# The causal mask moved from a VectorE reduction to a TensorE matmul, with the units in another order

## The chip, the cores and the metric

The kernel runs on one core of a Trainium2 chip. The metric is the device time of one execution in microseconds, as the median of several executions. In the traces PE is TensorE's matmuls, PEld its weight loads, DVE is VectorE, ACT is ScalarE, POOL is GpSimd and SP is the queue that issues the DMAs.

## The reference, cut to what matters

One layer: x of 512 tokens by 1024 channels is normalised, multiplied by an input matrix, and goes into three groups: a gated linear recurrence, "native sparse attention" (NSA, 8 query heads, 2 key heads) and "forgetting attention" (FOX, 8 heads with their own keys). The three outputs are gated, concatenated, multiplied by an output matrix and added to x. What matters here is the softmax of the attentions. With 512 tokens all 8 blocks of 64 keys are selected and the window holds all keys, so that the selected and the window branch of NSA are both plain causal attention, as FOX is with a bias for each key:

```
s = einsum('bqhd,bshd->bhqs', q, k) * ATTN_SCALE  (+ c_q - c_k for FOX)
mask = s_pos[None, :] <= t[:, None]
p = safe_softmax(s, mask)        # where(mask, s, -1e30); exp(s - max); / sum
o = einsum('bhqs,bshd->bqhd', p, v)
```

## The kernel before, in words

The work runs in stages: projections (PE, 512 columns wide, with each operand split in a high and a low part of type float32r, so three matmuls for each product), then the attention of NSA, more projections, the attention of FOX, the last projections and the output product.

An attention stage is a software pipeline over *units*. A unit is one head and one query tile t of 128 rows; it needs the keys 0 to (t+1)*128, so its scores are 128 to 512 columns wide. Eight units (two heads by four tiles) make a *pair*. NSA has 8 pairs (four pairs of heads, two branches) with 64 units; FOX has 4 pairs with 32 units. Within a pair the order of the tiles is `TILES = (1, 2, 0, 0, 3, 1, 2, 3)`, and the heads alternate.

Each engine runs the same loop over steps s, each in its own program order (`steps`, L381), and they are tied by semaphores:

- PE, `unit_scores(s)` (L1216): waits until the exponential of unit s-4 is done (`S_RING` = 4 score banks), then two matmuls with the queries as weights against the high and the low part of the keys (L1232, L1233); FOX has a third, of bf16, for the key bias ahead of them (L1231).
- DVE (L981 to L990): one custom instruction reads the scores in their bank and the row `mask_row`, writes the negated and masked scores back in the bank and makes the negative row maximum. `mask_row` is 512 columns: 384 zeros and the causal triangle of 128, of which the last n are taken. A second small record reads the accumulator out (L987 has both).
- ACT, `unit_exp(s)` (L624): exponential from the bank to `probs` with a row sum; the score is negated, so its scale is -1 (L634).
- DVE: reciprocal of the row sums of two units together (L1003).
- POOL: scales the probabilities by the reciprocal and the gate (L481).
- PE, `unit_transpose(s - T_LAG)` (L1235), five steps later: t+1 transposes of 128x128 (L1241), in one of two banks; it waits until the copy of the unit two earlier is done.
- The copy of the transposed tile to `pT`: by ACT for the tiles 2 and 3 (L644), by DVE for the tiles 0 and 1 (L996); `copied_by_act` (L354) decides it.
- PE, `pair_values` (L1244): the product with the values, key tile by key tile (L1260). `V_LAG` = 7 and `VISITS` place it: key tile 0 at step 15 after the first unit of its pair, key tiles 1 to 3 at step 18.

The last steps of a stage have no scores; the first projection after the stage stands among them (L1270). The constant triangle and the identity are loaded in `cst`; `ones`, for the first norm, shares the last 128 columns of `mask_row`.

Of the kernel before, what the change touches and what calls it, by code (L numbers as in the profile page):

```python
# [19 lines left out]
F32R = mybir.dt.float32r  # L20
# [34 lines left out]
FOX_END = AT["zn", 3] + 1  # L55
RAW, HL = 3, 4
AHEAD = 3
T_LAG, V_LAG = 5, 7
VISITS = {0: (0,), 3: tuple(range(1, NT))}
TILES = (1, 2, 0, 0, 3, 1, 2, 3)  # L60
S_RING, P_RING, M_RING, R_RING = 4, 6, 8, 4
KEYS = 3 * P
PT_W = (NT - 1) * KEYS + NT * P
# [31 lines left out]
def program(nc, xT, x_tok, w_in, w_out, chan, const, lru_w, cmp_w, out):  # L95
    ctx = ExitStack()
    with ctx:
# [10 lines left out]
        cst = sb("cst", [P, CONST_W])  # L108
        chn = sb("chn", [P, CH_W])
        ident, block_mean = (cst[:, o:o + P] for o in (IDENT, BLOCK))  # L110
        mask_row = sb("mask_row", [P, SEQ])
        ones = mask_row[:, SEQ - P:]
        head_sel_f = sb("head_sel_f", [P, HEADS * P], BF16)
        head_sel = head_sel_f[0:96, :].rearrange("p (h q) -> p h q", h=HEADS)
        log_f = head_sel_f[96:96 + HEADS, :].bitcast(F32)
# [185 lines left out]
        def unit(u):  # L301

            w, r = divmod(u, PAIR_UNITS)
            group, i, b = pairs[w]
            return group, 2 * i + r % 2, b, TILES[r]

        def scores_of(u):
            group, h, b, _ = unit(u)
# [43 lines left out]
            return lambda y: y[:, e, :], o_nsa[:, i, :]  # L352

        def copied_by_act(u):  # L354
            return unit(u)[3] >= NT - 2

        def wait_pT(eng, u):

# [98 lines left out]

        @block.gpsimd
        def _(pool):
            nc.gpsimd.memset(ones, 1.0).then_inc(ones_ready, 1)  # L460
            nc.gpsimd.memset(eps1[:, :], EPS)
            nc.gpsimd.memset(half_eps[:, 0:1], -0.5 * EPS)
            nc.gpsimd.memset(half_eps[:, 1:2], -32 * EPS)
            nc.gpsimd.memset(eps64[:, :], 64 * EPS)
            nc.gpsimd.memset(one1[:, :], 1.0)
            nc.gpsimd.memset(c_parts[:, :], 0.0)
            nc.gpsimd.memset(k_cmp[:, :, :], 0.0)
            nc.gpsimd.memset(mask_row[:, 0:SEQ - P], 0.0)
            nc.gpsimd.memset(v_cmp[:, :, :], 0.0)
            nc.gpsimd.memset(v_blocks[:, :, :], 0.0).then_inc(small_consts, 1)  # L470
            for k in POOL_SQUARES:
                pool.wait_ge(x_loaded[k], 16)
                nc.gpsimd.tensor_tensor(pool_square(k), x_raw[:, k, :], x_raw[:, k, :], ALU.mult).then_inc(x_sq_pool, 1)
            def scale_probs(first, last):
                for u in range(first, last):
                    group, h, b, t = unit(u)
                    q, n = u // 2, (t + 1) * P
                    pool.wait_ge(rcp_ready, q + 1)
                    p = probs_of(u, 0, n)
                    gate = gates[:, t, 3 * h + b:3 * h + b + 1] if group == "nsa" else one1[:, :]  # L480
                    nc.gpsimd.tensor_scalar(p, p, rcp[:, q % R_RING, u % 2:u % 2 + 1], gate,  # L481
                                            ALU.mult, ALU.mult).then_inc(p_scaled, 1)

            pool.wait_ge(small_consts, 1)
            for c in range(N_STREAM):
                if c == NSA_END + AHEAD:
                    pool.wait_ge(gates_ready, 1)
                    scale_probs(0, NSA_UNITS)
                if c == FOX_END + AHEAD:
                    scale_probs(NSA_UNITS, UNITS)  # L490
                j = c - AHEAD - 1
                if 0 <= j < LRU_T:

                    pool.wait_ge(lru_sig, 2 * j + 2)
                    nc.gpsimd.tensor_tensor(ig[:, j, :], ig[:, j, :], xc[:, j, :], ALU.mult).then_inc(lru_ix, 1)
                j = c - AHEAD - 1 - LRU_T
                if 0 <= j < LRU_T:
                    pool.wait_ge(lru_sqrt, j + 1)
                    pool.wait_ge(lru_ix, j + 1)
                    nc.gpsimd.tensor_tensor(ig[:, j, :], ig[:, j, :], u_pad[:, j, 0:SEQ],  # L500
                                            ALU.mult).then_inc(lru_ixs, 1)
# [3 lines left out]
        def _(act):  # L505
# [118 lines left out]
            def unit_exp(u):  # L624
                t, q = unit(u)[3], u // 2
                act.wait_ge(max_ready, u + 1)
                if u == P_RING - 1:
                    act.wait_ge(cmp_o, NT)
                if u >= P_RING:
                    act.wait_ge(pT_ready, u - P_RING + 1)  # L630
                if q >= R_RING:
                    act.wait_ge(rcp_ready, q - R_RING + 1)
                n = (t + 1) * P
                act.activation(probs_of(u, 0, n), SCORE[u % S_RING][:, 0:n], ACT.Exp, scale=-1.0,  # L634
                               bias=negmax[:, u % M_RING:u % M_RING + 1],
                               accum_out=rsum[:, q % R_RING, u % 2:u % 2 + 1]).then_inc(p_ready, 1)

            def attention(first, last):
                for s, inside in steps(first, last):
                    u = inside(s - T_LAG)  # L640
                    if u is not None and copied_by_act(u):
                        act.wait_ge(pT_ready, u + 1)
                        wait_pT_buffer(act, u)
                        act.activation(pT_of(u), PT[u % PTB][:, 0:(unit(u)[3] + 1) * P], ACT.Copy).then_inc(pT_act, 1)  # L644
                    if inside(s) is not None:
                        unit_exp(s)

# [85 lines left out]
        def _(dve):  # L733
# [239 lines left out]
            def attention(first, last):  # L973
                for s, inside in steps(first, last):
                    if s == 7:
                        cmp_out_read(NT - 1)
                    if s == 16:
                        lru_output(LRU_T - 1)
                    if first > 0 and s == first + 5:
                        z_times_o(FOX_END - 1)  # L980
                    if inside(s) is not None:  # L981
                        n = (unit(s)[3] + 1) * P
                        dve.wait_ge(s_ready, s + 1)
                        if s >= M_RING:
                            dve.wait_ge(p_ready, s - M_RING + 1)
                        scores = SCORE[s % S_RING][:, 0:n]
                        dve.tensor_tensor_reduce(scores, scores, mask_row[:, SEQ - n:], scale=-1.0, scalar=3.0e38,  # L987
                                                 op0=ALU.add, op1=ALU.min,
                                                 accum_out=negmax[:, s % M_RING:s % M_RING + 1])\
                           .then_inc(max_ready, 1)  # L990
                    u = inside(s - T_LAG)
                    if u is not None and not copied_by_act(u):
                        n = (unit(u)[3] + 1) * P
                        dve.wait_ge(pT_ready, u + 1)
                        wait_pT_buffer(dve, u)
                        dve.tensor_copy(pT_of(u), PT[u % PTB][:, 0:n]).then_inc(pT_dve, 1)  # L996
                    u = inside(s - 1)
                    if u is not None and u % 2:
                        q = u // 2
                        dve.wait_ge(p_ready, u + 1)  # L1000
                        if q >= R_RING:
                            dve.wait_ge(p_scaled, 2 * (q - R_RING) + 2)
                        dve.reciprocal(rcp[:, q % R_RING, :], rsum[:, q % R_RING, :]).then_inc(rcp_ready, 1)  # L1003
                    v = values_step(first, last, s - 1)
                    if v is not None and NT - 1 in v[1]:
                        finish_pair(v[0])
# [16 lines left out]
            split_low(1)  # L1023

            dve.wait_ge(const_loaded, 16)
            sel = work[0:96, 0:HEADS]
            link(dve.tensor_tensor(sel, cst[0:96, IDENT:IDENT + HEADS], cst[0:96, IDENT + 32:IDENT + 32 + HEADS],
                                   ALU.add))
# [6 lines left out]
            link(dve.tensor_tensor(csp[:, 0, :], csp[:, 0, :], csp[:, 1, :], ALU.add))  # L1035
            dve.tensor_scalar(csp[:, 0, :], csp[:, 0, :], 4.0, None, ALU.mult).then_inc(csp_ready, 1)
            dve.wait_ge(x_sq_used, KT)
            dve.tensor_copy(mask_row[:, SEQ - P:], cst[:, CAUSAL:CAUSAL + P])
            dve.memset(u_pad[:, :, 0:CONV - 1], 0.0)
            dve.wait_ge(std_ready, 1)  # L1040
            dve.reciprocal(rstd_bc[:, :], rstd_bc[:, :]).then_inc(rstd_ready, 1)
# [67 lines left out]
        def _(pe):  # L1109
# [106 lines left out]
            def unit_scores(u):  # L1216
# [13 lines left out]
                if group == "fox":  # L1230
                    pe.matmul(dst[:, 0:n], head_sel[:, h, :], c_parts[:, 0:n], start=True, stop=False)  # L1231
                pe.matmul(dst[:, 0:n], q, kh[:, 0:n], start=(group == "nsa"), stop=False)  # L1232
                pe.matmul(dst[:, 0:n], q, kl[:, 0:n], start=False, stop=True).then_inc(s_ready, 1)  # L1233

            def unit_transpose(u):  # L1235
                pe.wait_ge(p_scaled, u + 1)
# [44 lines left out]
            for k in range(KT):  # L1281
                if k in POOL_SQUARES:
                    pe.wait_ge(x_sq_pool, POOL_SQUARES.index(k) + 1)
                    square = pool_square(k)
                else:
                    i = VECTOR_SQUARES.index(k)
                    pe.wait_ge(x_sq, i + 1)
                    square = qr[:, i % 2, :]
                pe.matmul(MEAN[:, :], ones, square, start=(k == 0),
                          stop=(k == KT - 1)).then_inc(x_sq_used, 1)  # L1290
            for c in range(NSA_END):
                project(c)
# [152 lines left out]
```

## Time and profile before

| | |
|---|---|
| median of 3 runs | 458.05 us (458.02 to 459.54) |
| the profiled execution | 459.54 us, span 457.7 us |
| PE, PEld, DVE, ACT, POOL busy | 95%, 73%, 65%, 56%, 16% |
| mean granted clock of TensorE | 0.985 |
| attention of NSA | about 162.4 to 234.7 us |
| attention of FOX | about 325.4 to 370.7 us |

The span is from the first instruction to the last; busy times are unions over it. The end of a matmul is modelled in the records, so a sequence of matmuls is best read by the distance from start to start. The chain of waits is the chain of work that ended last, followed back from the end.

### The profile page before, as it was taken

What the parts mean: (1) busy time and instruction counts of PE and PEld (TensorE: products, weight loads), DVE (VectorE), ACT (ScalarE), POOL (GpSimd) and SP (SyncE); (2) the same over time, 40 slices, a digit from 0 to 9 for tenths busy, and PEclk for the clock granted to TensorE, in tenths of its full rate; (3) what the DMA queues carried; (4) which work ended last, traced back from release to release, by engine and by line L of the source; (5) the groups of instructions that cost most, each with busy time, mean ns of one, the idle gap of its engine ahead of it and who ended that gap; (6) DMA issues with size and microseconds to landing.
All of it is one profiled execution on the core that took longest, in us unless ns stands there. A gap on an engine that the chain in (4) does not pass through costs nothing.

```text
span 457.7 us, 6527 instructions
## 1 busy us (share of the span) xinstructions
PE 434.9 (95%) x2232; PEld 333.5 (73%) x2232; DVE 298.8 (65%) x631; ACT 255.7 (56%) x496; POOL 75.5 (16%) x122
## 2 busy tenths in 40 slices
PE   5899999999859989999999999999799999999997
PEld 1477688777848866676667897898577778888885
DVE  5975549887797998767427863857886448722204
ACT  4645695468734577878718873862487635311100
POOL 3002240000000036666500000000166300000000
PEclk9899999999997999999999999999999999999999
DMA  7822333432121210000011225372400012832004
GB/s 248 328 92 86 99 94 92 139 92 92 47 92 48 92 47 3 1 1 2 1 46 48 92 70 161 95 204 71 134 5 1 1 47 95 280 132 92 1 0 183
DMA packets 12961, 39.52 MB, mean 86 GB/s; under 512 B 1792, under 2 KB 2048, under 8 KB 12672
## 3 DMA queue, kind: packets, MB, share of 16 engines
q1 hardware_dynamic: 12928, 39.11, 26.5%
q8 instruction: 18, 0.29, 0.3%
q14 instruction: 15, 0.12, 0.1%
HBM read 32.81 MB, written 2.10 MB: 76 GB/s over the span
## 4 chain that ended last, share of the span: by engine, by line
PE 82%; DVE 9%; issue 3%; ACT 3%; DMA 2%; SPq 1%; POOL 0%; DVEq 0%; ACTq 0%; POOLq 0%
PE bank L1146 12%; PE bank L1148 12%; PE bank L1147 12%; PE bank L1260 6%; PE bank L1241 6%; PE bank L1363 5%; PE bank L1361 5%; PE bank L1362 5%; PE bank L1232 3%; PE bank L1233 3%; PE bank L1157 2%; PE bank L1126 2%; PE bank L1176 2%; PE bank L1128 2%; PE bank L1127 2%
## 5 line engine op out<-in xcount | busy, mean ns | idle before, releaser
L1146 PE MATMUL bank<-xh,wh 128*128 128x512 f32 (+1 forms) x264 | 112.4, 426 | 0.0
L1148 PE MATMUL bank<-xh,wl 128*128 128x512 f32 (+1 forms) x264 | 104.1, 394 | 0.0
L1147 PE MATMUL bank<-xl,wh 128*128 128x512 f32 (+1 forms) x264 | 103.5, 392 | 0.0
L791 DVE TENSOR_TENSOR wl<-raw,wh 128x1024 fp32r<-128x1024 f32 x51 | 62.0, 1219 | 30.2 <-ACT wh L513 29.8
L513 ACT ACTIVATE wh<-raw 128x1024 fp32r<-128x1024 f32 x51 | 53.0, 1049 | 29.6 <-PE bank L1363 27.0
L1146 PEld LDWEIGHTS bank<-xh,wh 128*128 128x128 f32 (+1 forms) x264 | 49.7, 188 | 14.6 <-issue 4.6
L1147 PEld LDWEIGHTS bank<-xl,wh 128*128 128x128 f32 (+1 forms) x264 | 49.7, 188 | 14.6 <-issue 4.2
L1148 PEld LDWEIGHTS bank<-xh,wl 128*128 128x128 f32 (+1 forms) x264 | 49.3, 187 | 11.8
L987 DVE CUSTOM_DVE_ANT_0 bank<-bank,mask_row 128x256 f32<-128x256 f32 (+3 forms) x96 | 46.8, 499 | 14.0 <-PE bank L1233 13.4
L481 POOL TENSOR_SCALAR probs<-probs,rcp,gates 128x384 f32<-128x384 f32 (+3 forms) x44 | 27.2, 628 | 115.4 <-DVE rcp L1003 115.3
L1363 PE MATMUL bank<-wh,yl 128*128 128x512 f32 x96 | 37.8, 394 | 0.0
L1361 PE MATMUL bank<-wh,yh 128*128 128x512 f32 x96 | 37.8, 394 | 0.0
L1362 PE MATMUL bank<-wl,yh 128*128 128x512 f32 x96 | 37.8, 394 | 0.0
L634 ACT ACTIVATE probs<-bank,negmax 128x256 f32<-128x256 f32 (+3 forms) x64 | 33.7, 530 | 5.3 <-DVE negmax L987 5.2
L644 ACT ACTIVATE pT<-bank 128x384 f32<-128x384 f32 (+1 forms) x48 | 26.1, 546 | 13.3 <-PE bank L1241 12.8
L1241 PE MATMUL bank<-cst,probs 128*128 128x128 f32 x160 | 28.4, 278 | 1.8 <-POOL probs L481 0.8
L1126 PE MATMUL bank<-wh,xh 128*128 128x256 f32 x96 | 28.5, 297 | 1.3 <-ACT v_nsa L603 1.3
L1127 PE MATMUL bank<-wl,xh 128*128 128x256 f32 x96 | 26.8, 280 | 0.0
L1128 PE MATMUL bank<-wh,xl 128*128 128x256 f32 x96 | 26.8, 280 | 0.0
L769 DVE TENSOR_TENSOR qr<-bank,rstd_bc 128x512 f32<-128x512 f32 (+1 forms) x19 | 13.1, 688 | 20.0 <-PE bank L1148 19.9
L1232 PE MATMUL bank<-kh_nsa,q_nsa 128*128 128x256 f32 (+3 forms) x64 | 25.1, 395 | 0.9 <-ACT probs L634 0.9
L1241 PEld LDWEIGHTS bank<-cst,probs 128*128 128x128 f32 x160 | 18.5, 140 | 7.4 <-POOL probs L481 3.3
(208 smaller groups left out, 786.2 us busy)
## 6 DMA issues: line engine op xcount, KB each, us to landing
raw<-in_w_in SPq DMA_DIRECT2D x39, 512.0 KB, 3.4
raw<-in_w_out SPq DMA_DIRECT2D x12, 512.0 KB, 3.4
x_raw<-in_xT SPq DMA_DIRECT2D x8, 256.0 KB, 6.1
x_res<-in_x_tok SPq DMA_DIRECT2D x1, 2048.0 KB, 9.6
out_y<-y_out SPq DMA_DIRECT2D x8, 256.0 KB, 2.1
cmp_w_sb<-in_cmp_w SPq DMA_DIRECT2D x1, 1024.0 KB, 9.9
kh_fox<-kh_fox SPq DMA_DIRECT2D x8, 128.0 KB, 2.3
kl_fox<-kl_fox SPq DMA_DIRECT2D x8, 128.0 KB, 2.4
```

The costliest lines, as they stand in the source:

```text
L513: act.activation(wh[:, c % HL, :], raw[:, c % RAW, :], ACT.Copy).then_inc(wh_ready, 1)
L791: dve.tensor_tensor(wl[:, c % HL, :], raw[:, c % RAW, :], wh[:, c % HL, :].bitcast(F32), ALU.subtract).then_inc(wl_ready, 1)
L987: dve.tensor_tensor_reduce(scores, scores, mask_row[:, SEQ - n:], scale=-1.0, scalar=3.0e38, op0=ALU.add, op1=ALU.min, accum_out=negmax[:, ...
L1126: pe.matmul(dst, xh[:, k, toks], hi[:, k], start=(k == 0), stop=False)
L1146: pe.matmul(dst, hi, xh[:, k, :], start=(k == 0), stop=False)
L1147: pe.matmul(dst, hi, xl[:, k, :], start=False, stop=False)
L1148: mm = pe.matmul(dst, lo, xh[:, k, :], start=False, stop=(k == KT - 1))
L1232: pe.matmul(dst[:, 0:n], q, kh[:, 0:n], start=(group == "nsa"), stop=False)
L1241: mm = pe.transpose(PT[u % PTB][:, cols], probs_of(u, j * P, (j + 1) * P), ident)
L1361: pe.matmul(dst, yh[:, e, toks], wh[:, c % HL, cols], start=(e == 0), stop=False)
L1362: pe.matmul(dst, yh[:, e, toks], wl[:, c % HL, cols], start=False, stop=False)
L1363: mm = pe.matmul(dst, yl[:, e, toks], wh[:, c % HL, cols], start=False, stop=(e == ET - 1))
```

## The change

The triangle is added by PE: a fourth matmul (third for NSA) after the two of the scores, with the identity as weights and the triangle of 128 columns as moving operand, both of float32r, into the last 128 columns of the unit's scores. DVE then makes only a reduction, `tensor_reduce` with max and negation, that writes nothing back in the bank. ACT's exponential has no scale. `mask_row` goes, with its memset on POOL (L468) and its copy on DVE (L1038, behind a wait); `ones` is a tile of its own, and DVE makes `ident_r` and `mask_r` with two copies ahead of its other small work (L1025). Only tile 3 is copied by ACT; tile 2 goes to DVE. The tiles come in the order 0, 0, 1, 1, 2, 2, 3, 3. `V_LAG` is 6 and the second visit is 4 steps after the first: key tile 0 at step 14, the others at step 18 as before.

```diff
-T_LAG, V_LAG = 5, 7
-VISITS = {0: (0,), 3: tuple(range(1, NT))}
-TILES = (1, 2, 0, 0, 3, 1, 2, 3)
+T_LAG, V_LAG = 5, 6
+VISITS = {0: (0,), NT: tuple(range(1, NT))}
...
-        mask_row = sb("mask_row", [P, SEQ])
-        ones = mask_row[:, SEQ - P:]
+        ones = sb("ones", [P, P])
+        ident_r = sb("ident_r", [P, P], F32R)
+        mask_r = sb("mask_r", [P, P], F32R)
...
-            return group, 2 * i + r % 2, b, TILES[r]
+            return group, 2 * i + r % 2, b, r // 2
...
         def copied_by_act(u):
-            return unit(u)[3] >= NT - 2
+            return unit(u)[3] == NT - 1
...
-            nc.gpsimd.memset(mask_row[:, 0:SEQ - P], 0.0)
...
-                act.activation(probs_of(u, 0, n), SCORE[u % S_RING][:, 0:n], ACT.Exp, scale=-1.0,
+                act.activation(probs_of(u, 0, n), SCORE[u % S_RING][:, 0:n], ACT.Exp,
...
-                        act.activation(pT_of(u), PT[u % PTB][:, 0:(unit(u)[3] + 1) * P], ACT.Copy).then_inc(pT_act, 1)
+                        act.activation(pT_of(u), PT[u % PTB][:, :], ACT.Copy).then_inc(pT_act, 1)
...
-                        scores = SCORE[s % S_RING][:, 0:n]
-                        dve.tensor_tensor_reduce(scores, scores, mask_row[:, SEQ - n:], scale=-1.0, scalar=3.0e38,
-                                                 op0=ALU.add, op1=ALU.min,
-                                                 accum_out=negmax[:, s % M_RING:s % M_RING + 1])\
-                           .then_inc(max_ready, 1)
+                        dve.tensor_reduce(negmax[:, s % M_RING:s % M_RING + 1], SCORE[s % S_RING][:, 0:n], AX.X,
+                                          ALU.max, negate=True).then_inc(max_ready, 1)
...
             dve.wait_ge(const_loaded, 16)
+            dve.tensor_copy(ident_r[:, :], ident)
+            dve.tensor_copy(mask_r[:, :], cst[:, CAUSAL:CAUSAL + P])
...
             dve.wait_ge(x_sq_used, KT)
-            dve.tensor_copy(mask_row[:, SEQ - P:], cst[:, CAUSAL:CAUSAL + P])
...
-                pe.matmul(dst[:, 0:n], q, kl[:, 0:n], start=False, stop=True).then_inc(s_ready, 1)
+                pe.matmul(dst[:, 0:n], q, kl[:, 0:n], start=False, stop=False)
+                pe.matmul(dst[:, t * P:n], ident_r[:, :], mask_r[:, :], start=False, stop=True).then_inc(s_ready, 1)
```

## Rows read from the trace of the kernel before

**Rows 1.** The page's first part: busy us (share) and instructions of each engine.
```profile
PE 434.9 (95%) x2232; PEld 333.5 (73%) x2232; DVE 298.8 (65%) x631; ACT 255.7 (56%) x496; POOL 75.5 (16%) x122
```

**Rows 2.** Windows: length, busy PE, PEld, DVE, ACT, POOL, then clock, DMA, GB/s.
```profile
162.40:175.20 12.80, 10.47 (x70) 8.20 (x70) 11.58 (x46) 11.19 (x35) 6.87 (x12) 1.00 0.14 43
...
183.90:222.40 38.50, 38.50 (x262) 26.44 (x264) 27.79 (x124) 31.26 (x101) 24.07 (x40) 1.00 0.00 1
...
325.40:341.10 15.70, 12.85 (x75) 10.07 (x74) 13.43 (x48) 11.58 (x36) 7.75 (x13) 0.89 0.21 69
...
341.10:358.30 17.20, 17.20 (x123) 12.56 (x122) 12.44 (x51) 12.71 (x42) 9.67 (x17) 1.00 0.01 1
```

**Rows 3.** Timeline, PE in the steady NSA stretch: start us, duration us, instruction.
```profile
200.86 0.34 PE L1233 MATMUL bank<-kl_nsa,q_nsa 128*128 128x384 f32 x1
...
201.03 0.60 PE L1241 MATMUL bank<-cst,probs 128*128 128x128 f32 x4
...
201.64 0.40 PE L1241 MATMUL bank<-cst,probs 128*128 128x128 f32 x2
...
203.59 0.28 PE L1233 MATMUL bank<-kl_nsa,q_nsa 128*128 128x128 f32 x1
...
203.70 0.52 PE L1241 MATMUL bank<-cst,probs 128*128 128x128 f32 x3
...
204.29 0.39 PE L1233 MATMUL bank<-kl_nsa,q_nsa 128*128 128x512 f32 x1
...
204.52 0.60 PE L1241 MATMUL bank<-cst,probs 128*128 128x128 f32 x4
...
205.59 0.34 PE L1233 MATMUL bank<-kl_nsa,q_nsa 128*128 128x384 f32 x1
...
205.90 0.52 PE L1241 MATMUL bank<-cst,std 128*128 128x128 f32 x3
```

**Rows 4.** Chain of waits: start us, length us, what, for five places on PE.
```profile
154.89 0.78 PE bank L1192 x7
...
191.60 1.01 PE bank L1260 x4
...
199.29 1.01 PE bank L1260 x4
...
202.05 1.45 PE bank L1260 x12
...
349.76 1.01 PE bank L1260 x4
...
358.34 1.01 PE bank L1260 x4
```

**Rows 5.** Groups by shape: xcount, busy us and mean ns of one, idle before.
```profile
L987 DVE CUSTOM_DVE_ANT_0 bank<-bank,mask_row 128x256 f32<-128x256 f32 x24 | 10.2, 425 | 4.1 <-PE bank L1233 4.0
...
L987 DVE DVE_READ_ACCUMULATOR2_ANT negmax<- 128x1 f32 x96 | 13.5, 141 | 0.0
...
L996 DVE COPY pT<-bank 128x256 f32<-128x256 f32 x24 | 10.1, 420 | 0.9 <-PE bank L1241 0.9
...
L996 DVE COPY pT<-bank 128x128 f32<-128x128 f32 x24 | 6.9, 286 | 0.8 <-PE bank L1241 0.8
...
L644 ACT ACTIVATE pT<-bank 128x384 f32<-128x384 f32 x24 | 11.9, 495 | 11.8 <-PE bank L1241 11.8
...
L917 DVE TENSOR_REDUCE cmp_stat<-qr 128x8 f32<-128x256 f32 x4 | 1.7, 420 | 0.6 <-ACT qr L670 0.5
```

**Rows 6.** Timeline of both fills: what PE waited for, in brackets.
```profile
163.76 1.28 ACT L705 ACT_TABLE_LOAD   x1
...
165.68 0.50 PE L1232 MATMUL bank<-kh_nsa,q_nsa 128*128 128x512 f32 x1 [0.88 <-ACT probs L634]
...
178.53 0.41 PE L1241 MATMUL bank<-cst,probs 128*128 128x128 f32 x2 [0.81 <-DVE pT L996]
...
329.82 0.61 PE L1231 MATMUL bank<-c_parts,head_sel_f 96*128 96x512 bf16 x1 [2.01 <-ACT work L634]
```

More of the change, by code:

```diff
@@ L459, in _ @@
         def _(pool):
-            nc.gpsimd.memset(ones, 1.0).then_inc(ones_ready, 1)
+            nc.gpsimd.memset(ones[:, :], 1.0).then_inc(ones_ready, 1)
             nc.gpsimd.memset(eps1[:, :], EPS)
@@ L1288, in _ @@
                     square = qr[:, i % 2, :]
-                pe.matmul(MEAN[:, :], ones, square, start=(k == 0),
+                pe.matmul(MEAN[:, :], ones[:, :], square, start=(k == 0),
                           stop=(k == KT - 1)).then_inc(x_sq_used, 1)
```

## The prediction

> **What bounds the kernel now.** I read the page's first part, then windows cut at the borders of the attention stages, then PE's timeline in one steady pair, then the chain of waits. The page has PE busy for 434.9 us of 457.7, far ahead of DVE with 298.8 and ACT with 255.7 [rows 1]. Since a matmul's end is modelled, that alone proves nothing, so I looked where the change acts. In the steady part of NSA's attention PE is busy for 38.50 us of 38.50, DVE for 27.79 and ACT for 31.26; in FOX's steady part PE has 17.20 of 17.20 [rows 2]. In the two fills (the stage's start to the first product with the values) PE is busy 10.47 of 12.80 us and 12.85 of 15.70 us, and is idle for 2.33 and 2.85 us; there DVE is the busiest, with 11.58 and 13.43 us [rows 2].
>
> To test the steady part by distances from start to start: a score matmul of 512 columns takes 0.23 us (204.29 to 204.52), of 384 columns 0.17 (200.86 to 201.03), of 128 columns 0.11 (203.59 to 203.70) [rows 3]; for 256 I take 0.13, between them. Two matmuls for each unit, eight units: 4 x (0.11 + 0.13 + 0.17 + 0.23) = 2.56 us. Twenty transposes at about 0.115 are 2.3 us. The values take 1.01 + 1.45 = 2.46 us. The sum is 7.3 us, and one pair follows the other after 7.69 us (191.60 to 199.29) [rows 4]. Of the 0.4 us left over one piece is a plain wait: a score matmul of 384 columns is followed after 0.31 us (205.59 to 205.90) in place of 0.17 [rows 3], 0.14 us, where the transposes of the next unit wait for an ACT copy of two units before. So PE sets the pace here, and what is added to it is paid.
>
> **The mask matmul.** 96 of them: 64 in NSA, 32 in FOX. Each has 128 columns and weights of its own, behind a score matmul and ahead of transposes. The nearest row is the 128-column score matmul, 0.11 us to the next transposes [rows 3]; a run of seven narrow float32r matmuls with new weights each, 64 columns wide, takes 0.78 us, also 0.111 each [rows 4], so that this is the pace of weight loads and not of columns. Low bound: a quarter of the 0.23 us of 512 columns, 0.057 us, if the weights of the neighbours hide fully. In between, four transposes and two 128-column matmuls took 0.61 us (201.03 to 201.64) [rows 3]; less 4 x 0.111 that leaves 0.083 each. High bound: 0.111 + 0.057 = 0.17 us, load and columns one behind the other. I take 0.111, the nearest row's: 96 x 0.111 = 10.7 us.
>
> That 0.111 us stands in the rows; the Trainium skill, "TensorE: Matmul & The Clock Gate", section on the back-to-back issue gap, gives about 81 ns for each 128-column matmul in a sustained stream of loads and matmuls, and its section on LDWEIGHTS P/1.2, 107 ns for 128 columns. By the second the sum stays as it is, by the first it is 96 x 0.081 = 7.8 us.
>
> **What hides of it.** The first product with the values comes at step 14 in the new order, so 15 units of each stage lie in the fills. There PE waits for others: in NSA until ACT's table load (163.76, 1.28 us long) has let the first exponential go, 0.88 us, and in FOX for an exponential too, 2.01 us [rows 6]. 15 x 0.111 = 1.7 us fits in the idle 2.33 and in the idle 2.85 us [rows 2]. So 30 masks cost nothing and 66 cost 7.3 us. If that cover is gone they cost 3.3 us more.
>
> **DVE.** It loses the accumulator read, 96 x 0.141 = 13.5 us in sum. The reduction in place of the custom instruction: the trace has tensor_reduce over 256 columns at 420 ns, against 425 ns for the custom one over 256 [rows 5], so no change; the bounds are 0.1 us to either side, since that row's input isn't in PSUM. It gains 24 copies of 384 columns: 286 ns for 128, 420 for 256 [rows 5], so about 554, 13.3 us. The sum is the same load as before, 72% of a steady pair, and hidden below PE. What is queued behind a copy on DVE is the next reduction, for which ACT waits; the steps have room for it, as the reduction of a unit has five steps (some 5 us) until its transposes.
>
> The row says that the reduction costs what the custom instruction did; the Trainium skill, "VectorE: DVE Perf Modes", rules for kernel authors, calls tensor_reduce the slowest DVE operation and advises against it on a hot path. If it meant the 0.1 us of my bound for each, DVE would have 9.6 us more, some 32 of a steady stretch of 42, and the sum would stay; only the fills would feel it, which is the rival without cover below.
>
> **ACT** loses 24 copies at 495 ns [rows 5], 11.9 us, and is farther below PE. That removes the 0.14 us of waiting [rows 3] in some six pairs of NSA: -0.8 us. In FOX a pair takes 8.58 us (349.76 to 358.34) [rows 4] and shows no such wait, so nothing there. What is late next is PE itself.
>
> **The order.** Work in a pair is the same. Small tiles first: the first exponential is one of 128 columns, the chain to the first transposes is some 0.4 us shorter; but the wide units follow each other, and DVE has both their reductions, so I give the fill nothing more. The 0.81 us wait of PE at 178.53 [rows 6] comes from the recurrence's output on DVE at step 16 and stays. At the end of a stage the last scores are two of tile 3, whose reduction, exponential and scaling stand open, with 16 transposes left in place of 14: +0.3 us for each stage, an estimate (0 to 1 us). Values at step 14: the last copy of the pair is made at step 12, so there is room of about a step.
>
> **The start.** One copy more on DVE (0.2 us) near 18 us, and one memset less on POOL; PE's projections run on for 40 us behind it and take their banks from a ring of three: 0, and 0.2 us if that cover is gone.
>
> **Sum:** 7.3 - 0.8 + 0.6 = +7.1 us. On the profiled execution that is 459.54 + 7.1 = 466.6; this execution is 1.5 us above the median of the three runs, and as the sum is a difference it goes on either; on the median: 458.05 + 7.1 = 465.1 us.
>
> **The rivals.**
> *Cheap masks.* The matmul costs its columns only, 0.057 us: 66 x 0.057 = 3.8, with the rest +3.6: 461.6 us. For it: the 0.61 us stretch that gave 0.083. Against: 0.111 in two places.
> *The fills hide nothing.* DVE has 11.58 of 12.80 us there [rows 2]; with four more copies of 0.55 us (2.2) for 15 accumulator reads less (2.1) it has no more room, and the mask stands in the chain from scores to reduction. 30 x 0.111 = 3.3 more: 468.4 us. A slower reduction would add to it.
> *Cheap masks and shorter fills.* 0.057 us and half of the idle time of both fills (2.6 us) gone through ACT's and DVE's relief: 3.6 - 2.6 = +1.0: 459.1 us.
> *ACT was the pace (the other side).* ACT's busy share is 31.26 of 38.50 [rows 2], and a wait of PE for its copies shows. If PE's records hide more such waits and the mask matmul slips into them, the relief counts and the mask doesn't. The gain is what PE waited for: 0.8 us and half the idle time of the fills, 2.6 us: 454.6 us. It decides from a mask price below about 0.03 us. Against it: the sum of distances leaves 0.4 us of 7.69 in a pair, 0.05 for each unit.
> The chip could also keep its full clock in FOX's start, where the granted clock was 0.89 in the fill [rows 2]; with half a microsecond less idle time it may; worth up to 1 us, within the range.
>
> **How the numbers follow.** Forecast 0.50 (its own range 463 to 467.5), cheap masks 0.18, no cover 0.14, cheap with shorter fills 0.10, ACT 0.08. The first three are slower by over 0.5% (2.3 us, about what a measurement of this kernel can tell from no change): 0.82. The fourth is the same: 0.10. Faster: 0.08. The range leaves out ACT's case and the tails: 460.5 to 469.5.
>
> **What would show it.** Right: a row for the mask matmul x96, and in the steady stretch a pair after 7.69 - 0.14 + 0.89 = 8.4 us in NSA and 8.58 + 0.89 = 9.5 in FOX, with PE busy throughout; the start of a mask to the transposes behind it 0.11 us; DVE's reduction over 256 columns near 0.42 us without an accumulator read; the end of NSA's attention some 5 us later and of FOX's 2 us later than that. Wrong: pairs still at 7.7 us, or at 8.0 (the cheap mask); DVE or ACT named in PE's waits of the steady part; fills longer by over 1 us.

## The result: 2.4% slower, and the profile after

The changed kernel takes 470.01 us (median of 4 runs, 469.82 to 470.20) against 458.80 us for the kernel before in the same comparison; the ratio is 1.0243, with a 95% interval of 1.0221 to 1.0265. That is +11.2 us, where +7.1 was forecast, and just above the range's upper end of 469.5.

The first part of the page of the changed kernel: PE is busy for 440.6 us, 5.7 more than in [rows 1], while the span grew by 9.6 us. So two fifths of the growth is not work of PE but waiting, and this is the least it can be: a wait shorter than what is left of the matmul record ahead of it doesn't show as idle.

```profile
span 467.3 us, 6623 instructions
PE 440.6 (94%) x2328; PEld 344.1 (74%) x2328; DVE 306.0 (65%) x560; ACT 248.4 (53%) x472; POOL 74.3 (16%) x121
```

The windows of the changed kernel (length, busy PE, PEld, DVE, ACT, POOL, clock, DMA, GB/s): the steady stretch of NSA's attention, then the fill and the steady stretch of FOX's.

```profile
184.10:227.80 43.70, 42.06 (x301) 31.50 (x301) 31.52 (x94) 27.86 (x91) 23.88 (x41) 1.00 0.01 2
331.00:347.40 16.40, 12.97 (x92) 11.16 (x90) 14.16 (x35) 11.57 (x33) 7.55 (x12) 1.00 0.27 95
347.40:366.00 18.60, 18.60 (x139) 14.33 (x138) 13.27 (x39) 11.51 (x37) 9.57 (x16) 1.00 0.01 2
```

In [rows 2] PE was busy for all of its 38.50 us in NSA's steady stretch. Now 1.64 us of 43.70 are idle. Over the whole execution PE's waits name VectorE's copies for 5.8 us (in total, times, longest), where the kernel before has 0.8:

```profile
PE bank L1239 <- DVE pT L992: 5.8, 12, 1.2
```

Of these 5.8 us only 0.9 lie in the steady stretch; the rest is in the fills and at the ends of the stages.

The chain of waits of the changed kernel has these first products with the values, one pair behind the other (start, length): 8.74 us from one to the next, where [rows 4] has 7.69.

```profile
201.55 1.08 PE bank L1258 x4
...
210.29 1.08 PE bank L1258 x4
```

And PE's and VectorE's timeline of one such place. Read it from the product with the values down: it ends at 202.56, and only then come the scores of the pair's last 512-wide unit. VectorE had waited 1.12 us for them when it began its reduction at 203.39; the copy at 204.00 stands behind that reduction, and it is the copy that the three transposes at 204.56 wait for (their bank held the unit two earlier). They come 0.45 us after the mask matmul at 204.11, where a mask matmul of such a narrow unit is otherwise followed after 0.11.

```profile
201.09 0.28 PE L1239 MATMUL bank<-cst,probs 128*128 128x128 f32 x1
...
201.55 1.08 PE L1258 MATMUL bank<-pT,v_nsa 128*64 128x512 f32 x4 [0.18 <-DVE pT L992]
...
202.56 0.50 PE L1229 MATMUL bank<-kh_nsa,q_nsa 128*128 128x512 f32 x1
202.90 0.39 PE L1230 MATMUL bank<-kl_nsa,q_nsa 128*128 128x512 f32 x1
203.13 0.22 PE L1231 MATMUL bank<-mask_r,ident_r 128*128 128x128 f32 x1
203.19 0.39 PE L1239 MATMUL bank<-cst,work 128*128 128x128 f32 x2
...
203.39 0.69 DVE L985 TENSOR_REDUCE negmax<-bank 128x1 f32<-128x512 f32 x1 [1.12 <-PE bank L1231]
...
204.00 0.41 DVE L992 COPY pT<-bank 128x256 f32<-128x256 f32 x1
...
204.11 0.28 PE L1231 MATMUL bank<-mask_r,ident_r 128*128 128x128 f32 x1
...
204.53 0.41 DVE L992 COPY pT<-bank 128x256 f32<-128x256 f32 x1
204.56 0.52 PE L1239 MATMUL bank<-cst,probs 128*128 128x128 f32 x3 [0.17 <-DVE pT L992]
```

The same lines show the mask matmul: it starts at 203.13 and the transposes start at 203.19, 0.06 us later.

### The profile page after: what moved, and what is told of

It reads as the page before. It is cut to its first block, busy times and chain, and to the rows that moved or that the text cites. A ratio compares the mean times of both kernels' runs of the same rounds, so it can differ in the third digit from the quotient of the medians.

```text
span 467.3 us, 6623 instructions
## 1 busy us (share of the span) xinstructions
PE 440.6 (94%) x2328; PEld 344.1 (74%) x2328; DVE 306.0 (65%) x560; ACT 248.4 (53%) x472; POOL 74.3 (16%) x121
## 4 chain that ended last, share of the span: by engine, by line
PE 78%; DVE 12%; issue 4%; ACT 3%; DMA 1%; POOL 0%; SPq 0%; DVEq 0%; ACTq 0%
PE bank L1143 12%; PE bank L1145 11%; PE bank L1144 11%; PE bank L1258 6%; PE bank L1239 5%; PE bank L1359 4%; PE bank L1361 4%; PE bank L1360 4%; PE bank L1229 3%; PE bank L1154 2%; PE bank L1230 2%; PE bank L1123 2%; PE bank L1173 2%; PE bank L1125 2%; PE bank L1124 2%
## 5 line engine op out<-in xcount | busy, mean ns | idle before, releaser
L985 DVE TENSOR_REDUCE negmax<-bank 128x1 f32<-128x128 f32 (+3 forms) x96 | 46.1, 485 | 22.9 <-PE bank L1231 22.4
L480 POOL TENSOR_SCALAR probs<-probs,rcp,gates 128x128 f32<-128x128 f32 (+3 forms) x44 | 26.3, 608 | 121.2 <-DVE rcp L999 121.1
L633 ACT ACTIVATE probs<-bank,negmax 128x128 f32<-128x128 f32 (+3 forms) x64 | 33.5, 527 | 14.8 <-DVE negmax L985 13.8
L992 DVE COPY pT<-bank 128x128 f32<-128x128 f32 (+2 forms) x72 | 29.5, 414 | 0.0
L1229 PE MATMUL bank<-kh_nsa,q_nsa 128*128 128x128 f32 (+3 forms) x64 | 25.3, 396 | 0.6 <-ACT probs L633 0.6
L643 ACT ACTIVATE pT<-bank 128x512 f32<-128x512 f32 x24 | 14.1, 597 | 17.2 <-PE bank L1239 17.1
```

The lines of the kernel that those rows point to most:

```text
L985: dve.tensor_reduce(negmax[:, s % M_RING:s % M_RING + 1], SCORE[s % S_RING][:, 0:n], AX.X, ALU.max, negate=True).then_inc(max_ready, 1)
```

## The experiments

All kernels were timed in five rounds, in four groups on four chips, each against the kernel before on its own chip; the ratios are given with their 95% intervals, and the us are the ratio's distance from 1 times 458.8. (Some expectations speak of differences of medians instead, which are up to 0.7 us larger.) The change has four parts, and each was made alone: the mask (M), the copies (C), the tile order (T) and the earlier first visit to the values (V). The effects don't add up (3.9 + 2.6 + 2.7 + 6.4 = 15.6 us, against 11.1 together), so what a part costs depends on what else is in the kernel.

The table puts all runs side by side; the last six rows are explained where their edits are shown. NSA and FOX are the lengths of the two attention stages, from the first score matmul to the first projection matmul behind the last pair's scores; "pair" is the mean distance of the first visits of NSA's second to seventh pair. All three are read from the timelines.

| kernel | ratio | us | NSA | pair | FOX |
|---|---|---|---|---|---|
| before | 1 | 0 | 64.25 | 7.70 | 37.12 |
| M | 1.0086 | +3.9 | 66.73 | 8.18 | 38.53 |
| M without its matmuls | 0.9986 | -0.6 | 64.03 | 7.70 | 36.80 |
| C | 1.0056 | +2.6 | 66.25 | 7.98 | 37.24 |
| T | 1.0059 | +2.7 | 66.03 | 7.82 | 37.86 |
| V | 1.0139 | +6.4 | 68.55 | 8.21 | 38.93 |
| T and V | 1.0208 | +9.5 | 72.97 | 8.57 | 38.95 |
| M and C | 1.0129 | +5.9 | 68.42 | 8.39 | 39.06 |
| M, C and T | 1.0118 | +5.4 | 67.59 | 8.18 | 38.89 |
| M, T and V | 1.0255 | +11.7 | 72.43 | 8.78 | 39.50 |
| all | 1.0243 | +11.1 | 72.14 | 8.75 | 39.51 |
| all without the mask matmuls | 1.0195 | +8.9 | 71.05 | 8.57 | 38.60 |
| visit one step later than before | 1.0093 | +4.3 | 67.83 | 8.30 | 37.83 |
| V, copy ahead of reduction | 1.0101 | +4.6 | 67.49 | 7.90 | 38.12 |
| before, copy ahead of reduction | 1.0024 | +1.1 | 64.73 | 7.70 | 37.62 |
| all, copy ahead of reduction | 1.0240 | +11.0 | 72.66 | 8.66 | 39.88 |
| before, product between scores and transposes | 1.0011 | +0.5 | 64.69 | 7.66 | 37.23 |
| all, the same at step 15 | 1.0135 | +6.2 | 67.79 | 8.14 | 39.24 |

**The mask alone** (M), with VectorE's plain reduction:

```diff
-                pe.matmul(dst[:, 0:n], q, kl[:, 0:n], start=False, stop=True).then_inc(s_ready, 1)
+                pe.matmul(dst[:, 0:n], q, kl[:, 0:n], start=False, stop=False)
+                pe.matmul(dst[:, t * P:n], ident_r[:, :], mask_r[:, :], start=False, stop=True).then_inc(s_ready, 1)
```

> The kernel before with the mask part alone: the triangle by TensorE and tensor_reduce on VectorE; order of the tiles, lags and copies as before. Theory A (the mask matmul costs little, the order costs much): in the changed kernel the mask takes 0.06 us ahead of transposes and 0.11 us for tile 0, so 0.58 us a pair or 7 us in all, some of it in the fills: +4 to +6 us. Theory B (the mask matmul is the whole loss, nothing hidden): about +10 to +11 us.

Measured: 1.0086 (1.0065 to 1.0108). That the mask alone carries the whole loss falls; 3.9 us lies at the low end of theory A's 4 to 6.

**The same without the mask matmuls**, which leaves the causal mask out:

> As the mask part alone, but the mask matmul is left out, so that future keys are not masked; tensor_reduce stays. It prices the reduction: theory A and B both say the reduction costs what the custom instruction did without its accumulator read, so -1 to 0 us against the kernel before. A slower reduction chain would show as +1 us or more. The difference to the mask part alone is the price of 96 mask matmuls.

Measured: 0.9986 (0.9972 to 1.0000). The reduction in place of the custom instruction is worth about half a microsecond (0 to 1.3 by the interval), and a pair stays at 7.70 us. The two kernels' medians, 462.82 and 457.85 us, were taken side by side: 4.97 us for 96 matmuls (4.6 by the two ratios), about 0.05 us each as a mean over all of them, those that a wait hides included. In the timeline of M's steady pair a mask matmul is followed after 0.06 us behind wider scores and after 0.11 for tile 0, so 6 x 0.06 + 2 x 0.11 = 0.58 us a pair. NSA's pair grows by less, 0.48, because one mask matmul fills part of the 0.14 us for which the transposes waited for ScalarE's copy [rows 3]: scores of 384 columns are followed by them after 0.23 us, mask included, where it was 0.31. FOX's pair, which had no such wait, grows by 0.60 (8.58 to 9.18).

**The copies alone** (C):

```diff
-            return unit(u)[3] >= NT - 2
+            return unit(u)[3] == NT - 1
```

> The kernel before with the copies alone: tile 2 copied by VectorE in place of ScalarE. Theory A: the 0.14 us wait on a ScalarE copy goes in each NSA pair, but VectorE gets 13 us more: between -1 and +1 us. Rival: VectorE's copies come late behind its reductions and TensorE waits for them: +3 us or more.

Measured: 1.0056 (1.0039 to 1.0073), between the two. The wait for a ScalarE copy did not go. The distance from the 384-wide scores to the next transposes is 0.31 us here as it was in [rows 3]:

```profile
215.51 0.34 PE L1233 MATMUL bank<-kl_nsa,q_nsa 128*128 128x384 f32 x1
215.82 0.52 PE L1241 MATMUL bank<-cst,probs 128*128 128x128 f32 x3
```

These transposes wait for the copy of the unit two earlier, and that is a unit of tile 3, which ScalarE copies in both kernels. VectorE's timeline of that kernel has the place. A 384-wide copy and the addition of a finished pair's output (L969) stand ahead of the reduction of a 512-wide unit:

```profile
190.23 0.56 DVE L996 COPY pT<-bank 128x384 f32<-128x384 f32 x1
190.70 0.68 DVE L969 TENSOR_TENSOR o_nsa<-bank,o_nsa 128x512 f32<-128x512 f32 x1
191.30 0.69 DVE L987 CUSTOM_DVE_ANT_0 bank<-bank,mask_row 128x512 f32<-128x512 f32 x1
```

L969 runs in every second pair of NSA and the pairs of that kernel are 7.7 and 8.1 us long by turns. That is an agreement of two patterns; no run takes L969 away.

**The schedule alone** (T and V):

```diff
-T_LAG, V_LAG = 5, 7
-VISITS = {0: (0,), 3: tuple(range(1, NT))}
+T_LAG, V_LAG = 5, 6
+VISITS = {0: (0,), NT: tuple(range(1, NT))}
...
-            return group, 2 * i + r % 2, b, TILES[r]
+            return group, 2 * i + r % 2, b, r // 2
```

> The kernel before with the order alone: tiles 0,0,1,1,2,2,3,3 and the values at steps 14 and 18; mask and copies as before. Theory A: narrow units one after the other give TensorE less than 0.6 us for each step while VectorE still has the wide units of three and five steps before, so TensorE waits for the copies: +3 to +5 us. Theory B: 0 within 1 us.

Measured: 1.0208 (1.0187 to 1.0229), +9.5 us, over twice the middle of theory A's range. The part to which the prediction gave 0.6 us costs most of the loss when it is made alone.

**The schedule taken apart.** First the tile order alone (T):

> The kernel before with the tiles in the order 0,0,1,1,2,2,3,3 and nothing else; V_LAG 7 and the visits as before. The order part as a whole cost +10.2 us, with 8.5 us a pair in NSA's steady stretch in place of 7.7. Theory A (neighbouring narrow units starve TensorE while VectorE works through the wide ones): nearly all of it is here, +8 to +11 us. Rival C (the earlier product with the values waits for the last copies): at most +3 us here.

Measured: 1.0059 (1.0040 to 1.0077). Theory A, that narrow units beside each other starve PE, falls: 2.7 us, not 8 to 11. Of these only 0.6 lie in the five steady pairs of the table (0.12 each). Then the visit alone (V), only the first two lines of the diff:

> The kernel before with the values at steps 14 and 18 in place of 15 and 18, tiles in the old order. Theory A: within 1 us of the kernel before. Rival C: +5 us or more.

Measured: 1.0139 (1.0120 to 1.0157). One product of 1.0 us in each pair, made one step earlier, costs 6.4 us over 12 pairs. Rival C has the number but not the mechanism: the product starts 0.20 to 0.24 us after the transposes ahead of it in six of NSA's first seven pairs, and 0.20 is the distance in the kernel before, so it does not wait for the last copies. The timeline of that kernel (PE and VectorE):

```profile
200.52 1.08 PE L1260 MATMUL bank<-pT,v_nsa 128*64 128x512 f32 x4
...
201.53 0.50 PE L1232 MATMUL bank<-kh_nsa,q_nsa 128*128 128x512 f32 x1
...
202.30 0.70 DVE L987 CUSTOM_DVE_ANT_0 bank<-bank,mask_row 128x512 f32<-128x512 f32 x1 [1.09 <-PE bank L1233]
...
202.74 0.34 PE L1233 MATMUL bank<-kl_nsa,q_nsa 128*128 128x384 f32 x1
202.92 0.14 DVE L987 DVE_READ_ACCUMULATOR2_ANT negmax<- 128x1 f32 x1
202.92 0.29 DVE L996 COPY pT<-bank 128x128 f32<-128x128 f32 x1
203.12 0.42 DVE L987 CUSTOM_DVE_ANT_0 bank<-bank,mask_row 128x256 f32<-128x256 f32 x1
203.35 0.63 PE L1241 MATMUL bank<-cst,probs 128*128 128x128 f32 x4 [0.27 <-DVE pT L996]
```

VectorE has nothing to do for 1.09 us, from the second half of the product until the scores behind it are complete; then it has the 512-wide reduction, and behind it the copy that frees a transpose bank. PE's four transposes start 0.61 us after the score matmul at 202.74; in the kernel before they follow after 0.17 (200.86 to 201.03) [rows 3]. The difference, 0.44 us, is nearly all of the 0.51 by which NSA's pair grew. The eight NSA pairs account for some 4 of the 6.4 us. FOX's stage is 1.8 us longer though its pairs grew by only 0.2 each, and the granted clock has a part in that (last section). In the kernel before, the same reduction lies beside the product:

```profile
199.02 0.27 PE L1241 MATMUL bank<-cst,work 128*128 128x128 f32 x1
...
199.22 1.08 PE L1260 MATMUL bank<-pT,v_nsa 128*64 128x512 f32 x4
199.34 0.70 DVE L987 CUSTOM_DVE_ANT_0 bank<-bank,mask_row 128x512 f32<-128x512 f32 x1
199.95 0.14 DVE L987 DVE_READ_ACCUMULATOR2_ANT negmax<- 128x1 f32 x1
199.95 0.29 DVE L996 COPY pT<-bank 128x128 f32<-128x128 f32 x1
```

There it starts at 199.34 and the copy behind it is over at 200.24, when the product that began at 199.22 is just over too.

**The visit one step later than before:**

```diff
-T_LAG, V_LAG = 5, 7
-VISITS = {0: (0,), 3: tuple(range(1, NT))}
+T_LAG, V_LAG = 5, 8
+VISITS = {0: (0,), 2: tuple(range(1, NT))}
```

> The kernel before with the first visit to the values at step 16 in place of 15, the second at step 18 as before. Theory D: at step 16 the product comes after the scores of the last wide unit of the pair, as at step 15, so within 1 us of before. A rival by which the gain is just lateness would have it faster by 2 us or more.

Measured: 1.0093 (1.0072 to 1.0115). Neither side had this. Later is dearer too, so lateness as such is no gain, and theory D doesn't say why this place is bad. Its trace shows where nearly all of a pair's 0.60 us lie, in the two steps just ahead of the product:

```profile
215.68 0.28 PE L1233 MATMUL bank<-kl_nsa,q_nsa 128*128 128x256 f32 x1
216.13 0.30 PE L1241 MATMUL bank<-cst,probs 128*128 128x128 f32 x1 [0.17 <-ACT pT L644]
```

The transposes come 0.45 us after the scores, where 0.12 is the distance in the kernel before, because they wait for a copy by ScalarE; and the product follows after another 0.44 (at 216.57), where it was 0.20. What makes that ScalarE copy late wasn't tested.

**The order of VectorE's own step.** Copy ahead of reduction, with the early visit, in the kernel before, and in the changed kernel. The edit moves these lines ahead of the reduction of the step:

```diff
+                    u = inside(s - T_LAG)
+                    if u is not None and not copied_by_act(u):
+                        n = (unit(u)[3] + 1) * P
+                        dve.wait_ge(pT_ready, u + 1)
+                        wait_pT_buffer(dve, u)
+                        dve.tensor_copy(pT_of(u), PT[u % PTB][:, 0:n]).then_inc(pT_dve, 1)
                     if inside(s) is not None:
```

> The kernel before with the first visit to the values at step 14 in place of 15, as in the run that cost 1.4% (+6.4 us), and besides VectorE's copy of the transposed unit ahead of its reduction in each step. Theory D (order in VectorE's program: the reduction of the last 512-wide unit waits behind the values, the copies stand behind the reduction, and TensorE's transposes two units later wait for them): +1 to +3 us. Rival E (the late reduction itself is the loss, copies or not): +5 to +7 us.

> The kernel before with the copy ahead of the reduction in VectorE's step and nothing else; the control of the run beside it. Theory D: within 1 us of before, since there no copy comes late. Rival E: +1 to +3 us, as each reduction then waits for transposes.

> The changed kernel (+11.2 us) with the copy ahead of the reduction in VectorE's step. Theory D: most waits of TensorE for copies go, what stays is the mask, +5 to +7 us. Rival E: +10 to +13 us.

Measured: 1.0101 (1.0082 to 1.0119) with the early visit, 1.0024 (1.0009 to 1.0039) in the kernel before (+1.1 us, where theory D's figures end and rival E's begin), 1.0240 (1.0216 to 1.0264) in the changed kernel. With the early visit a pair falls from 8.21 to 7.90 us and the loss from 6.4 to 4.6 (of which some may be the clock, last section), so a part of it is the copy behind the reduction; the rest stays. In the changed kernel it helps nothing, against theory D's 5 to 7 us. Rival E has the changed kernel's figure. So the order within VectorE's step is not the root, only one way in which a late start is passed on.

**The product between the two places.** This tells delayed scores from delayed transposes. In the kernel before PE makes scores, transposes, product at step 15; with V it makes the product ahead of both. Here it stands between them:

```diff
                     if inside(s) is not None:
                         unit_scores(s)
+                    v = values_step(first, last, s)
+                    if v is not None and 0 in v[1]:
+                        pair_values(*v)
                     if inside(s - T_LAG) is not None:
                         unit_transpose(s - T_LAG)
-                    v = values_step(first, last, s)
-                    if v is not None:
+                    if v is not None and 0 not in v[1]:
                         pair_values(*v)
```

> The kernel before with the first product with the values between the scores and the transposes of step 15 (before: behind both; in the run that cost +6.4 us: ahead of both). Theory D (the last 512-wide scores and their reduction must not stand behind the product): 0 to +1.5 us. Rival G (the product must stand behind the transposes, whose copy the next ones need): +4 to +6 us.

Measured: 1.0011 (0.9996 to 1.0026), +0.5 us in place of V's +6.4. A pair takes 7.66 us, and VectorE's reduction starts 0.22 us after the product:

```profile
199.53 0.48 PE L1232 MATMUL bank<-kh_nsa,q_nsa 128*128 128x512 f32 x1
199.84 0.40 PE L1233 MATMUL bank<-kl_nsa,q_nsa 128*128 128x512 f32 x1
...
200.16 1.08 PE L1260 MATMUL bank<-pT,v_nsa 128*64 128x512 f32 x4
...
200.38 0.70 DVE L987 CUSTOM_DVE_ANT_0 bank<-bank,mask_row 128x512 f32<-128x512 f32 x1
```

The transposes stand behind the product as with V, and that costs next to nothing. The scores do not, and this is what NSA's pair gets back: 8.21 to 7.66 us.

> The changed kernel with its first product behind the last 512-wide scores and ahead of that step's transposes; the tile order, the mask and the copies stay changed. Theory D: near the changed kernel with the visit at step 15, +7 to +9 us against before in place of +11.2. Rival G: +10 to +12 us.

Measured in the changed kernel: 1.0135 (1.0113 to 1.0158), +6.2 us in place of +11.1, somewhat better than theory D's 7 to 9.

**The changed kernel with only the visit taken back** (M, C and T):

> The changed kernel with V_LAG 7 and the old visits (steps 15 and 18). Theory D: mask and copies together cost +6.0 us, the tile order alone +2.6, so +7 to +9 us; the earlier visit then is the rest of the changed kernel's +11.2.

Measured: 1.0118 (1.0098 to 1.0139), +5.4 us, below what D's sum gave. V is worth 11.1 - 5.4 = 5.7 us there, half of the whole loss, about as much as by itself. NSA's pair is 8.18 us here, against 8.75.

**Mask and copies together**, and **the changed kernel with ScalarE's copies**:

> The changed kernel with the order part taken back: mask by TensorE, tile 2 copied by VectorE, old tile order, values at steps 15 and 18. Singly the mask part cost +4.0 us and the copies +3.0 us. If they add up: +7 us. Theory A expects somewhat less, +4 to +6: where TensorE has more work of its own it waits less for the copies.

> The changed kernel with tile 2 copied by ScalarE again. Alone the copies cost +3.0 us. If TensorE waits for VectorE anyway in the new schedule, taking copies from VectorE helps: +8 to +10 us. If the copies no longer matter there: +11 us.

Measured: 1.0129 (1.0107 to 1.0150) and 1.0255 (1.0233 to 1.0276). M and C nearly add up (3.9 + 2.6 against 5.9). With T they come to 5.4: beside the mask and the copies the tile order costs nothing that these intervals can tell. And in the changed kernel the copies cost nothing either, 11.7 without them against 11.1, which is within the intervals. Why T is free there and costs 2.7 us alone stays open.

**The changed kernel without its mask matmuls**, which leaves the causal mask out:

> The changed kernel without its mask matmuls, so that future keys are not masked. Theory A: TensorE waits for VectorE in the new order, so taking 96 matmuls of 0.06 us away gives back less than the 5.0 us that they cost in the old order: +8 to +11 us against the kernel before, where the changed kernel has +11.2. Theory B of the prediction (66 masks exposed at 0.111 us): +4 us.

Measured: 1.0195 (1.0171 to 1.0218). The 96 matmuls cost 2.2 us in the changed kernel, and 4.6 by the same reckoning in the old schedule: where PE waits for VectorE, they stand partly in its waits. The granted clock was lower in this run (0.977 to 0.989, against 0.982 to 0.993 with them), so 2.2 is rather too low.

## Why the prediction was wrong, by its steps

**What bounds.** That PE sets the pace of the steady part held for the kernel before. For the changed kernel it did not: the busy PE of the steady window went from all to 42.06 of 43.70 us. The prediction asked only whether each engine's sum of work stayed below PE's. It did: VectorE is busy for 31.52 of 43.70 us, the same 72% as before. The loss came with VectorE at 72%, by when its work begins and not by how much there is.

**The mask matmul, mis-sized.** Taken at 0.111 us, it measured 0.06 behind scores of 256 columns or more, three quarters of the cases, near the low bound of 0.057, and 0.11 behind those of tile 0; 0.073 in the mean of a pair. The row was read wrongly: 0.111 is the distance of two matmuls that are both narrow and both load weights. Behind a score matmul of 256 columns or more the identity's load is hidden under that matmul (in the trace it runs from 202.90 to 203.09, under the scores that start at 202.90), and the mask takes 0.06 us (203.13 to 203.19 above). The Trainium skill, "TensorE: Matmul & The Clock Gate", section on the back-to-back issue gap, puts an isolated 128-column matmul at about 56 ns, and the 0.06 us behind a wide one agrees with that. Its section on LDWEIGHTS has P/1.2 ns for a load of P columns, 107 ns for 128, and the 0.11 us where narrow follows narrow agrees with that. In the old schedule the mask came to 3.9 us with the reduction, where the prediction had 7.3. With the copies it came to 5.9, where the prediction had 7.3 - 0.8 = 6.5: that these agree is luck, as a matmul priced too high covers copies priced as a gain.

**What the fills hide.** 30 of 96 were to be hidden there. M adds 2.5 + 1.4 = 3.9 us to the stages, and eight pairs at 0.48 and four at 0.60 would be 6.2. So 2.3 us were saved outside the steady pairs. Some 0.5 of that is the cheaper reduction (the stages of the run without mask matmuls), and 1.8 us at 0.07 each are about 25 hidden matmuls, an estimate, where the prediction counted 30. The step held.

**VectorE.** The reduction's price held: 417 ns over 256 columns, 0.6 us for the whole kernel. The copies' price held as well (549 ns for 384 columns, forecast 554), but that they hide below PE did not hold. They alone cost 2.6 us. The rule of the Trainium skill against tensor_reduce on a hot path ("VectorE: DVE Perf Modes", rules for kernel authors) doesn't show here: the run without mask matmuls was no slower than the custom instruction.

```profile
L985 DVE TENSOR_REDUCE negmax<-bank 128x1 f32<-128x256 f32 x24 | 10.0, 417 | 8.8 <-PE bank L1231 8.8
L992 DVE COPY pT<-bank 128x384 f32<-128x384 f32 x24 | 13.0, 549 | 0.0
```

(Groups by shape of the changed kernel.)

**ACT, -0.8 us: missed.** The wait of 0.14 us for a ScalarE copy [rows 3] was to go with tile 2's copies. It is for a copy of tile 3, which stays on ScalarE, and with C alone it is still there (0.31 us from the scores to the transposes). The mask matmul fills part of it instead.

**The order, 0 and +0.6 us: the step that failed.** "Values at step 14: the last copy of the pair is made at step 12, so there is room of about a step." That asks whether the product has its inputs in time. The copies are indeed made in time. Yet in NSA's first seven pairs of the changed kernel the product comes 0.42 to 0.47 us after the transposes ahead of it (201.09 to 201.55), against 0.20 in the kernel before (199.02 to 199.22). The program has eight waits ahead of the product, one for each unit's copy, all fulfilled by 200.92. In each of these seven places three or four of them stand as semaphore records of PE's queue between the transposes and the product, one every 0.11 us; where the distance is 0.20, in FOX's first three pairs and in NSA's first seven of the kernel before, there is one or none. So they are waits that PE's queue could not get through ahead of time, as it was held at the transposes until ScalarE's copy was made at 200.92. That is read from the traces; no run takes the waits away.

What the step left out is who waits behind the product: the next scores, and VectorE for them. The prediction named what is queued behind a copy on VectorE, and did not name what is queued behind 1.0 us of matmuls on PE. V cost 6.4 us alone and 5.7 in the changed kernel. T cost 2.7 alone and nothing that could be told beside M and C.

The steady NSA pair of the changed kernel adds up from these pieces: 0.58 us of mask matmuls, 0.34 of waiting at the transposes behind the late reduction, about 0.25 ahead of the product, less the 0.14 of the old wait, which the new order doesn't have; in sum 1.03 us, where the pair grew by 1.05.

**The rivals.** "The fills hide nothing" was nearest in number (468.4) and had the wrong mechanism: most of the loss is in the steady pairs, 8.75 against 7.70. "Cheap masks" (0.057 us) was right in its price and had 0.18; in it the order cost 0.6 us too. No rival had the order as a real cost, and so the range ended too low. By stages, NSA is 7.9 us longer, where about 5 was said, and FOX 2.4 where 2 was said. The signs of being wrong that the prediction named did show: VectorE stands in PE's waits of the steady part.

## What to carry to other kernels

In a software pipeline over several engines, a block of work on the pacing engine can be moved only if what is queued behind it isn't what another engine waits for next: here it had to come directly behind the widest scores, so that their reduction lies beside it, and both one step earlier and one step later cost more. An engine at 72% can still cost time; check the start of its longest instruction, not only its share. Before a wait of one engine for another is counted as a gain, find out which unit's work it waits for. Price an added instruction by its neighbours: here a narrow matmul cost 0.06 us behind a wide one and 0.11 behind a narrow one.

## What the runs showed of the hardware that wasn't expected

The granted clock of TensorE in FOX's fill fell in some of the profiled executions and not in others. In the changed kernel it stayed at 1.00 through the fill (window above); in the kernel before it was 0.89 there [rows 2]; with V alone it was at 0.50, the lower of its two levels, from 334 to 338 us, after PE had been busy for 0.12 us of the two from 332 to 334. Windows of the kernel with V alone:

```profile
332.00:334.00 2.00, 0.12 (x2) 0.00 (x0) 1.83 (x7) 1.97 (x5) 0.00 (x0) 0.86 0.85 262
334.00:336.00 2.00, 1.87 (x6) 1.27 (x7) 0.85 (x4) 1.44 (x7) 1.07 (x2) 0.50 0.70 231
336.00:338.00 2.00, 2.00 (x10) 1.84 (x9) 1.97 (x6) 0.78 (x2) 1.63 (x3) 0.50 0.03 12
```

So FOX's 2.4 us in the changed kernel may be small partly because its fill ran at full clock. It is not shown to be a matter of the kernel, as executions of one kernel differ too. Those of the kernel before with a mean granted clock of 0.984 or 0.985 took 459.7 us in the mean, those with 0.988 or 0.989 took 458.5. The four executions of V alone had 0.981 to 0.984, and the kernel with the product between scores and transposes 0.985 to 0.989. By the same slope, and this is an estimate, 1 to 1.5 us of V's 6.4 go with the clock and not with the late reduction; the 5.7 us in the changed kernel were taken at clocks that are nearly alike (0.982 to 0.993 against 0.985 to 0.989).
